# Eighty slots over both token tiles, a first gather by the pick matrix with tanh gates, and a first stage in quarters of the features

### What does this kernel compute?

```python
h = concatenate([meta, x])                       # (272, 1024)
h = h + pool_mixer(rms_norm(h, pool_norm), pool_w) * pool_scale   # windows 2, 4, 8, 16, one per 256 features
h = h + swiglu(rms_norm(h, dense_norm), dense_w_gate, dense_w_up, dense_w_down)   # hidden 3584
h = h + conv_mixer(rms_norm(h, conv_norm), conv_w_in, conv_kernel, conv_w_out)    # causal, 3 taps
n = rms_norm(h, moe_norm)
logits = n @ moe_router                          # 8 experts
top_v, top_i = top_k(logits, 2)
top_w = softmax(top_v)                           # gates of the two chosen experts
for e in range(8):
    h = h + gates[..., e:e+1] * swiglu(n, moe_w_gate[e], moe_w_up[e], moe_w_down[e])
return rms_norm(h, final_norm)[:, 16:]
```

### Which lines change?

The slots of an expert go from 48 per token tile (96) to 80 over both tiles, so ranks are counted over all 256 tokens, and an expert with over 80 tokens calls for eight more passes. The separate permutation matrix goes; the first gather is an accumulated matmul with the 0/1 pick matrix over both tiles in place of transposing matmuls. The two gates come from a tanh on ScalarE and five GpSimd operations, where they came from an exp and seven VectorE operations. In TensorE's order the logits of the last features come ahead of their squares, and the count of ranks ahead of two residual transposes; two residual copies of ScalarE go behind the first gather. In the first stage the tokens are split in four quarters of 256 features, the mean of a window waits for its quarter alone, the first projection comes ahead of the third mean, and PSUM banks and the order of transposes are changed to fit.

```diff
-    HALF = 48
-    CAP = (SEQ // P) * HALF
-    ROUNDS = -(-P // HALF)
+    CAP = 80
+    ROUNDS = -(-SEQ // CAP)
...
         hn = place("hn", A_AH, [P, TT, D], F32)
-        perm = place("perm", A_AL, [P, TT, P], F32)
-        xg_hi = place("xg_hi", A_AH + 8192, [P, KD, TT, HALF], F32R)
-        xg_lo = place("xg_lo", A_AL + 8192, [P, KD, TT, HALF], F32R)
+        xg_hi = place("xg_hi", A_AH + 8192, [P, KD, CAP], F32R)
+        xg_lo = place("xg_lo", A_AL + 8192, [P, KD, CAP], F32R)
         mT_hi = place("mT_hi", A_AH + 12288, [P, 4, CAP], F32R)
         mT_lo = place("mT_lo", A_AL + 12288, [P, 4, CAP], F32R)
...
+
+            half = 0.5
+            pool.wait_ge(gap_tanh, 1)
+            pool.tensor_scalar(gw[:, 2, :], gw[:, 1, :], -half, half, ALU.mult, ALU.add).then_inc(gate_step, 1)
+            pool.tensor_scalar(gw[:, 3, :], gw[:, 1, :], half, half, ALU.mult, ALU.add).then_inc(gate_step, 1)
+            pool.wait_ge(gate_step, 2)
+            first, second = (gw[:, 2 + i, :].rearrange("p (a e) -> p a e", e=1).to_broadcast([P, TT, E]) for i in range(2))
+            pool.tensor_tensor(gated[:, :, :], oh2[:, :, :], second, ALU.mult).then_inc(gate_step, 1)
+            pool.tensor_tensor(info[:, :, :, 2], oh1[:, :, :], first, ALU.mult).then_inc(gate_step, 1)
+            pool.wait_ge(gate_step, 4)
+            pool.tensor_tensor(info[:, :, :, 2], info[:, :, :, 2], gated[:, :, :], ALU.add).then_inc(gates_done, 1)
             pool.wait_ge(racc_done, 2 * TT)
...
-            token_hi(0)
-            act.wait_ge(tok_turned, 4)
-            nc.scalar.activation(X[:, 0:4, P:2 * P], ps[:, 2, :].rearrange("p (k t) -> p k t", k=4), ACT.Copy).then_inc(x_act, 1)
-            nc.scalar.activation(X[:, :, 2 * P:T], ps[:, 4, 0:KD * (T - 2 * P)].rearrange("p (k t) -> p k t", k=KD),
-                                 ACT.Copy).then_inc(x_act, 1)
-            token_hi(1)
...
-            act.wait_ge(x_dve, 4)
-            normed(range(4))
+
+            token_hi(0)
+            token_hi(1)
+            act.wait_ge(x_dve, 3)
+            normed(range(2))
+            token_hi(2)
+            act.wait_ge(tok_turned, 3)
+            nc.scalar.activation(X[:, 0:4, P:2 * P], ps[:, 2, :].rearrange("p (k t) -> p k t", k=4), ACT.Copy).then_inc(x_act, 1)
+            act.wait_ge(tok_turned, 5)
+            nc.scalar.activation(X[:, :, 2 * P:T], ps[:, 4, 0:KD * (T - 2 * P)].rearrange("p (k t) -> p k t", k=KD),
+                                 ACT.Copy).then_inc(x_act, 1)
+            token_hi(3)
+            normed(range(2, 4))
             hi(2)
             normed(range(4, 6))
...
-            residual_out(2)
-            residual_out(3)
+            nc.scalar.activation(warm[:, 0:1], eps, ACT.Silu)
             act.wait_ge(logit_gap, 1)
-            nc.scalar.activation(gw[:, 1, :], gw[:, 0, :], ACT.Exp).then_inc(gap_exp, 1)
-
-            nc.scalar.activation(warm[:, 0:1], eps, ACT.Silu)
-            act.wait_ge(hn_turned, 2 * TT)
-            act.dma_start(gfin[:, :], final_norm.rearrange("(a d) -> a d", a=1).to_broadcast([P, D])).then_inc(final_in, 16)
...
-            gathered(0)
+            turned(0)
+            residual_out(2)
+            residual_out(3)
+            act.dma_start(gfin[:, :], final_norm.rearrange("(a d) -> a d", a=1).to_broadcast([P, D])).then_inc(final_in, 16)
...
-            dve.wait_ge(tok_turned, 2)
-            nc.vector.tensor_copy(X[:, 0:4, 0:P], ps[:, 0, :].rearrange("p (k t) -> p k t", k=4)).then_inc(x_dve, 1)
+            for h in range(2):
+                dve.wait_ge(tok_turned, h + 1)
+                nc.vector.tensor_copy(X[:, 4 * h:4 * h + 4, 0:P], ps[:, h, :].rearrange("p (k t) -> p k t", k=4)).then_inc(x_dve, 1)
             dve.wait_ge(tok_root, 1)
             nc.vector.reciprocal(tss, tss).then_inc(tok_inverse, 1)
-            dve.wait_ge(tok_turned, 3)
-            nc.vector.tensor_copy(X[:, 4:8, 0:P], ps[:, 1, :].rearrange("p (k t) -> p k t", k=4)).then_inc(x_dve, 1)
             dve.wait_ge(tok_inverse, 1)
             dve.wait_ge(tok_pad, 2)
             token_lo(0)
-            dve.wait_ge(tok_turned, 5)
-            nc.vector.tensor_copy(X[:, 4:8, P:2 * P], ps[:, 3, :].rearrange("p (k t) -> p k t", k=4)).then_inc(x_dve, 1)
             dve.wait_ge(tok_turned, 6)
             nc.vector.tensor_copy(prm[:, :], ps[:, 6, 0:64]).then_inc(x_dve, 1)
             token_lo(1)
+            nc.vector.tensor_copy(X[:, 4:8, P:2 * P], ps[:, 3, :].rearrange("p (k t) -> p k t", k=4)).then_inc(x_dve, 1)
+            token_lo(2)
+            token_lo(3)
             dve.wait_ge(bands, N_BANDS)
...
                 if g == 0:
+                    lo(2)
                     lo(3)
...
-            dve.wait_ge(root_done, 3)
-            nc.vector.reciprocal(rstd, rstd).then_inc(rstd_done, 1)
-            dve.wait_ge(rstd_done, 1)
...
                 ins = nc.vector.max_index(ix[:, tt, :], mx[:, tt, :], lg[:, tt, :])
             link(ins)
             link(nc.vector.tensor_copy(ixf[:, :, :], ix[:, :, :]))
+            dve.wait_ge(root_done, 3)
+            nc.vector.reciprocal(rstd, rstd).then_inc(rstd_done, 1)
             numbers = iota[:, 0:E].rearrange("p (a e) -> p a e", a=1).to_broadcast([P, TT, E])
...
             link(nc.vector.tensor_tensor(oh2[:, :, :], numbers, ixf[:, :, 1:2].to_broadcast([P, TT, E]), ALU.is_equal))
-            link(nc.vector.tensor_tensor(mask[:, :, :], oh1[:, :, :], oh2[:, :, :], ALU.add))
-            nc.vector.tensor_scalar(rest[:, :, :], mask[:, :, :], -1.0, 1.0, ALU.mult, ALU.add).then_inc(mask_done, 1)
+            nc.vector.tensor_tensor(mask[:, :, :], oh1[:, :, :], oh2[:, :, :], ALU.add).then_inc(mask_done, 1)
             link(nc.vector.tensor_tensor(gw[:, 0, :], mx[:, :, 1], mx[:, :, 0], ALU.subtract))
...
 
             dve.wait_ge(mask_done, 1)
             dve.wait_ge(pos_ready, 1)
 
-            def counted(at_):
-                return ps[:, 6, at_:at_ + TT * E].rearrange("p (a e) -> p a e", a=TT)
-
-            nc.vector.scalar_tensor_tensor(out=rank[:, :, :], in0=counted(32), scalar=1.0, in1=mask[:, :, :],
-                                           op0=ALU.add, op1=ALU.mult)
-            link(nc.vector.scalar_tensor_tensor(out=rest[:, :, :], in0=counted(64), scalar=1.0, in1=rest[:, :, :],
-                                                op0=ALU.add, op1=ALU.mult))
-            nc.vector.tensor_scalar(slot_of[:, :, 0:E], rank[:, :, :], -1.0, None, ALU.add)
-            link(nc.vector.scalar_tensor_tensor(out=place_of[:, :, 0:E], in0=rank[:, :, :], scalar=-1.0, in1=rest[:, :, :],
-                                                op0=ALU.add, op1=ALU.add))
+            link(nc.vector.scalar_tensor_tensor(out=rank[:, :, :], in0=ps[:, 6, 32:32 + TT * E].rearrange("p (a e) -> p a e", a=TT),
+                                                scalar=1.0, in1=mask[:, :, :], op0=ALU.add, op1=ALU.mult))
+            link(nc.vector.tensor_scalar(slot_of[:, :, 0:E], rank[:, :, :], -1.0, None, ALU.add))
 
             def make_pick(t, pick=pick):
                 for tt in range(TT):
-                    ins = nc.vector.tensor_scalar(pick[:, tt, tt * HALF:(tt + 1) * HALF], iota[:, 0:HALF],
-                                                  slot_of[:, tt, bass.ds(t, 1)], None, ALU.is_equal)
+                    ins = nc.vector.tensor_scalar(pick[:, tt, :], iota[:, 0:CAP], slot_of[:, tt, bass.ds(t, 1)], None, ALU.is_equal)
                 return ins
 
-            for tt in range(TT):
-                ins = nc.vector.tensor_scalar(perm[:, tt, :], iota[:, :], place_of[:, tt, 0:1], None, ALU.is_equal)
-            ins.then_inc(perm_done, 1)
...
-
-            dve.wait_ge(gap_exp, 1)
-            link(nc.vector.tensor_scalar(gw[:, 2, :], gw[:, 1, :], 1.0, None, ALU.add))
-            link(nc.vector.reciprocal(gw[:, 2, :], gw[:, 2, :]))
-            link(nc.vector.tensor_tensor(gw[:, 3, :], gw[:, 1, :], gw[:, 2, :], ALU.mult))
-            for tt in range(TT):
-                link(nc.vector.tensor_scalar(info[:, tt, :, 2], oh1[:, tt, :], gw[:, 2, tt:tt + 1], None, ALU.mult))
-                nc.vector.scalar_tensor_tensor(out=info[:, tt, :, 2], in0=oh2[:, tt, :], scalar=gw[:, 3, tt:tt + 1],
-                                               in1=info[:, tt, :, 2], op0=ALU.mult, op1=ALU.add).then_inc(gates_done, 1)
-
-            def gathered(t):
-                for tt in range(TT):
-                    dve.wait_ge(xg_hi_done, TT * t + tt + 1)
-                    nc.vector.tensor_tensor(xg_lo[:, :, tt, :], gathered_in(tt), xg_hi[:, :, tt, :].bitcast(F32),
...
-            fill_wait(7, 5)
-            pe.wait_ge(tok_in[2], 16)
-            for c in range(KD):
-                last = nc.tensor.transpose(ps[:, 4, c * R:(c + 1) * R], tok[0:R, 2, c * P:(c + 1) * P], ident[0:R, 0:R])
-            last.then_inc(tok_turned, 1)
-            fill_wait(7, 3)
+            fill_wait(7, 8)
             for a in range(2):
                 pe.wait_ge(tok_in[a], 32 if a == 0 else 16)
...
```

(131 more changed lines are left out.)

27 lines of the change are left out of this document (8 added, 19 removed).

### What does the profiler show before the change?

One profiled execution on the slowest core, in us unless ns is written; L12 is line 12 of the kernel. 1 busy time (PEld: TensorE's weight loads), 2 busy tenths in 40 slices (PEclk: granted clock), 3 DMA queues, 4 the chain that ended last, 5 costly groups with the idle time before them and its releaser, 6 DMA issues.

```text
span 1353.4 us, 21894 instructions
## 1 busy us (share of the span) xinstructions
PE 1341.2 (99%) x7427; PEld 1052.1 (78%) x7427; DVE 1093.0 (81%) x1186; ACT 924.1 (68%) x1075; POOL 171.3 (13%) x124
## 2 busy tenths in 40 slices
PE   9999999999999999999999999999999999999997
PEld 8999999999977777777777777777777777776775
DVE  6766665487588889888888988888898889879887
ACT  7545444343487777777777877777787777768776
POOL 5000000010025001202200120220022013002200
PEclk9999999999999999999999999999999999999999
DMA  9655564645499999999999999999999999999990
GB/s 311 216 177 173 185 224 153 215 156 187 156 344 387 385 375 364 377 371 380 371 376 373 367 380 364 376 363 376 380 366 369 386 360 375 381 376 372 374 380 32
DMA packets 207927, 427.40 MB, mean 316 GB/s; under 512 B 7876, under 2 KB 54020, under 8 KB 207892
## 3 DMA queue, kind: packets, MB, share of 16 engines
q1 hardware_dynamic: 205124, 417.23, 84.9%
q0 software_dynamic: 2480, 8.91, 2.4%
q10 hardware_dynamic: 288, 0.79, 0.2%
HBM read 420.09 MB, written 6.82 MB: 315 GB/s over the span
## 4 chain that ended last, share of the span: by engine, by line
PE 97%; DVE 2%; issue 0%; POOL 0%; DVEq 0%; ACT 0%; POOLq 0%
PE ps L1354 23%; PE ps L1355 23%; PE ps L1356 23%; PE ps L1117 8%; PE ps L1119 8%; PE ps L1118 8%; PE ps L1391 1%; PE ps L1179 0%; PE ps L1338 0%; DVE w_lo L798 0%; PE ps L1133 0%; DVE n_lo L805 0%; PE ps L1164 0%; PE ps L1267 0%; PE ps L1260 0%
## 5 line engine op out<-in xcount | busy, mean ns | idle before, releaser
L798 DVE TENSOR_TENSOR w_lo<-raw,w_hi 128x1024 fp32r<-128x1024 f32 x792 | 918.0, 1217 | 63.3 <-ACT w_hi L583 63.0
L583 ACT ACTIVATE w_hi<-raw 128x1024 fp32r<-128x1024 f32 x792 | 795.4, 1055 | 122.1 <-PE ps L1356 83.6
L1354 PE MATMUL ps<-w_hi,xg_hi 128*96 128x512 f32 x896 | 355.5, 397 | 1.0 <-DVE xg_lo L1035 1.0
L1356 PE MATMUL ps<-w_hi,xg_lo 128*96 128x512 f32 x896 | 352.5, 393 | 0.0
L1355 PE MATMUL ps<-w_lo,xg_hi 128*96 128x512 f32 x896 | 352.4, 393 | 0.0
L1356 PEld LDWEIGHTS ps<-w_hi,xg_lo 128*96 128x96 f32 x896 | 144.5, 161 | 62.9
L1354 PEld LDWEIGHTS ps<-w_hi,xg_hi 128*96 128x96 f32 x896 | 144.8, 162 | 60.0 <-issue 1.1
L1355 PEld LDWEIGHTS ps<-w_lo,xg_hi 128*96 128x96 f32 x896 | 144.9, 162 | 59.4
L1117 PE MATMUL ps<-n_hi,w_hi 128*128 128x258 f32 x640 | 182.6, 285 | 0.2 <-DVE n_lo L805 0.2
L1118 PE MATMUL ps<-n_lo,w_hi 128*128 128x258 f32 x640 | 181.4, 283 | 0.0
L1119 PE MATMUL ps<-n_hi,w_lo 128*128 128x258 f32 x640 | 181.1, 283 | 0.0
(11 more groups left out here) (210 smaller groups left out, 1045.7 us busy)
## 6 DMA issues: line engine op xcount, KB each, us to landing
raw<-moe_w_gate SPq DMA_DIRECT2D x112, 1024.0 KB, 7.1
raw<-moe_w_up SPq DMA_DIRECT2D x112, 1024.0 KB, 7.6
raw<-moe_w_down SPq DMA_DIRECT2D x112, 1024.0 KB, 7.9
raw<-dense_w_gate SPq DMA_DIRECT2D x14, 1024.0 KB, 5.1
raw<-dense_w_up SPq DMA_DIRECT2D x14, 1024.0 KB, 5.1
raw<-dense_w_down SPq DMA_DIRECT2D x14, 1024.0 KB, 5.0
raw<-conv_w_in SPq DMA_DIRECT2D x12, 1024.0 KB, 5.3
raw<-conv_w_out SPq DMA_DIRECT2D x4, 1024.0 KB, 5.0
```

Of the source, the lines that this page charges most:

```text
L583: nc.scalar.activation(w_hi[:, q % RING, :], raw_sub(q), ACT.Copy).then_inc(hi_done, 1)
L798: nc.vector.tensor_tensor(w_lo[:, q % RING, :], raw_sub(q), w_hi[:, q % RING, :].bitcast(F32), ALU.subtract).then_inc(lo_done, 1)
L1354: mm(o, tok_hi, wh, start=first, stop=False)
L1356: return mm(o, tok_lo, wh, start=False, stop=last_one)
```

### What were the times without the change?

| what | value |
|---|---|
| median of three executions | 1355.3 us |
| the profiled execution: its own time, its span | 1355.27 us, 1353.4 us |
| TensorE busy, VectorE busy, ScalarE busy, GpSimd busy | 1341.2, 1093.0, 924.1, 171.3 us |
| TensorE in the chain that ended last | 97% of the span |
| granted TensorE clock over the span | 0.998 |
| data moved from 1200 to 1300 us | 373 GB/s |
| data moved from 390 to 400 us | 403 GB/s |
| ScalarE waiting for TensorE before a weight split, 440 us to the end | 78.5 us in 241 waits |
| one weight matmul of a pass in the chain (96 stationary columns, 512 move) | 0.23 us |
| one combining matmul at the end in the chain (128 stationary columns, 512 move) | 0.23 to 0.25 us |

### What was expected?

TensorE was taken to bound the kernel, filling 97% of the chain of waits. 1355.3 - 4.0 (transposes) - 1.5 (routing) - 1.0 (first stage) = 1348.8 us, range 1344.5 to 1352.5.

### Did it help?

Run time stayed within half a per cent, down by 0.27%.

The kernel after takes 1350.07 us in the median of 20 executions, against 1355.24 us for the kernel before in 20 on the same terms. The ratio is 0.9973 with a 95% interval of 0.9966 to 0.9980: 5.2 us or 0.4% between the medians. The ratio is that of the means, 1351.59 and 1355.25 us, and shows less, since some executions of the kernel after are longer. The 20 of the kernel before all lie between 1355.08 and 1355.61. The profiled execution is the one of 1351.73 us, with a span of 1349.8 us.

The account below looks back on a forecast made before the run.

Parts of the forecast that it names:

- Transposes, forecast 4.0 us: Expert passes: 288 transposes, priced nearly in proportion to columns moved, each 0.0138 us cheaper at 80 columns, 4.0 us in all.
- distance of 120.3 us from pass to pass: Expert passes before the change: spacing of row transposes, (1335.6 - 493.7) / 7, used to price eight more passes.
- Weight matmuls, forecast no gain: Expert passes: 512 columns move before and after; 0.23 us at 96 stationary columns, about the same at 128, so no gain.
- Routing, forecast 1.5 us: Routing: logits skip 0.79 us of squares, permutation's 0.48 us goes; against that a dearer gather, GpSimd's gates; 1.5 us kept.
- the gates on GpSimd: Routing: GpSimd's chain of gates may now be last; set against the gains there, with no size of its own.
- First stage, forecast 1.0 us: First stage: quarters start the first mean about 1.2 us sooner, with more instructions after; 1.0 us kept.
- Eight more passes for an expert with over 80 tokens: Expert stage, strongest way to slower: over 80 of 256 tokens, about 2311 us; slower as a whole had 0.07.
- The milder one: Passes and routing: 128-column weight load paces transposes, GpSimd delays first pass; 1355 us or little over; slower overall 0.07.

### Why was the prediction right in its direction and size, and where its terms were off?

The forecast was 1348.8 us, range 1344.5 to 1352.5, with 0.84 for faster. Measured were 1350.07 us and 5.2 us gained where 6.5 were summed. By the profiles and runs the expert stage gave 3.9 us, the first stage 1.1 and the routing 0.3.

**Main cause.** Narrowing the slots from 96 to 80 shortens TensorE's row of work in each expert pass, and TensorE sets the time. The distance from pass to pass fell from 120.19 to 119.75 us, 3.5 us in eight passes, and with what lies ahead of and behind them the expert stage is 3.9 us shorter. With 96 slots put back and all else as changed the passes lay 120.19 us apart again and the kernel took 1354.02 us.

**Transposes, forecast 4.0 us.** The step priced a transpose in proportion to the columns it moves, all 36 of a pass on the path. The mechanism was right, the size was not: they gave about 2.6 us. The start of four transposes to the weight matmul behind them lost 0.04 us, not the 0.055 of the sum, and the eight row transposes at the end of a pass, forecast to give 0.11 us, gave 0.03: they had left the chain, which went through two copies of ScalarE and VectorE. That the expert stage as a whole still gave 3.9 us, close to the 4.0, is luck: the rest came from weight matmuls and from the small matmuls that send the slots on (about 0.3 us), for which the forecast had nothing, and from work ahead of and behind the passes. The forecast's distance of 120.3 us from pass to pass was also 0.1 us too long: it took the start of the last of eight row transposes for that of the first.

**Weight matmuls, forecast no gain.** The forecast took 0.23 us at 96 and at 128 stationary columns as no difference. That reading was too coarse for 4032 matmuls. Between the kernels with 96 and with 80 slots the distances of one pass add up to 115.18 and 115.10 us, 0.7 us in eight passes. With the stationary blocks alone put back to 96 columns, the passes lay 119.89 us apart instead of 119.75, 1.1 us in all, but 0.06 us of a pass there has another cause than the columns, as the kernel with 96 slots throughout doesn't have it. The Trainium skill, "TensorE: Matmul & The Clock Gate", section "LDWEIGHTS (loading the stationary operand)", says that a weight load's time goes by its columns. The trace agrees in direction, 148 ns listed at 80 columns and 161 at 96, and of these 13 ns under 0.2 reach the distance between matmuls; the rest is hidden behind the 512 columns that move.

**Routing, forecast 1.5 us.** Logits ahead of squares and the lost permutation did bring the matrix for the gather 1.2 us sooner, and the gather starts 0.9 us sooner. The gates' leaving VectorE shortened the way from the end of the gather to the first pass by 1.1 us. The gather itself was underpriced: 16 full float32 matmuls took 3.65 us, 0.228 us each, where 16 transposing ones took 1.97. Of the stage 0.3 us is left. With half of the gather left out the kernel took 1348.63 us, 1.4 us less, so the gather is what ended last there; the gates on GpSimd, which the forecast feared, did not.

**First stage, forecast 1.0 us.** This held. With the old first stage put back alone, eight of ten executions took 1351.06 to 1351.21 us, 1.1 us more than the 1350.0 of the changed kernel.

**What the forecast left out.** It had no term for TensorE's clock. In the kernel before it stays up: all its 66 executions took 1355.05 to 1355.61 us, and the 46 whose clock is listed have a mean of 0.998 or 0.999. In the changed one five of 20 executions have a mean clock of 0.993 and take 5.7 us more, which gives the whole gain back. No trace shows one of these five. With the old first stage put back, an execution 5.7 us above the others was profiled, with the same mean clock: it stood at 0.50 from 373.1 to 386.8 us, in the routing, so there the fall most likely lies in the five too. In the first stage there are shorter falls: the profiled execution of the change had one of 3.4 us, which cost 1.7 us. Taking work from TensorE in both places made the mean clock lower in all 11 executions (0.991 to 0.995, median 1356.44 us). Adding filling matmuls in the first stage and moving two groups of transposes in the routing ahead of the ranks didn't cure the routing: six of 11 executions stood at 1353 to 1354.6 us. So that the falls hang on what TensorE does there is shown in one direction; what exactly in the new routing lets the clock go isn't settled. Idle time in it doesn't tell the kernels apart: in the routing of the kernel before TensorE was busy for 0.86 and 0.75 us of two microseconds, and no execution fell, while the falls of 13.7 us came behind a microsecond with 0.94 us busy.

The Trainium skill, "TensorE: Matmul & The Clock Gate", section "Part 4: PE-mode transpose", says that the clock gate doesn't count transposes as TensorE being busy in the same way. The kernel before doesn't bear this out as the cause: it has the same residual transposes in the routing and gathers by 16 transposes more (1.97 us), with the clock at 1.00 all the while in its profile. No run here separates transposes from other matmuls of the same length.

**The rivals.** Eight more passes for an expert with over 80 tokens didn't come: there are 64 row transposes, so eight passes. It was a rival that the traces couldn't bound. The milder one, that a weight load of 128 columns sets the transposes' pace and GpSimd holds the first pass up, to 1355 us, didn't come either: those loads are listed with 141 ns in both kernels, yet four transposes got 0.04 us cheaper, and the gates came ahead of the gather's end.

### What carries over to other kernels?

When TensorE is the bound and a stage has thousands of matmuls, price a narrower operand on every instruction that has it, the weight loads too, and by the distance of starts over a whole pass rather than by one rounded duration: a hundredth of a microsecond in four transposes and a fraction of a nanosecond in 4032 matmuls both count. Take that distance from the first instruction of one group to the first of the next, since the last start in a list is that of the last instruction of its group. When a transposing gather becomes an accumulated matmul, take the price of a full float32 matmul for it (0.228 us here, where a transposing one took 0.12). Between two stages look at the granted clock in more than one execution: one fall there can cost as much as the tuning gained.

### What did the runs show of the hardware?

- A float32 matmul with a 128-column stationary block took 0.228 us in a train of 16 whether 80 or 96 columns moved (3.65 and 3.66 us), while four transposes still got cheaper from 96 to 80 columns (0.28 to 0.24 us to the next matmul).
- In these stretches the granted clock had two values only, 1.00 and 0.50 of 2.4 GHz (what lies between is a microsecond with both), and stayed at 0.50 for 3.4 us (the changed kernel, first stage), for 6.8 us (residual transposes ahead of the ranks, routing, and with less work in both places, twice) or for 13.7 us (old first stage, routing, and wide stationary blocks, routing). TensorE was busy for all of that time, and in the microsecond ahead of the longest falls it was busy for 0.94 us.
- The same kernel on the same chip has executions with and without a fall: by the times and mean clocks, eight without and two with it with the old first stage. One profile is one draw from them.
